# A width-31 depthwise convolution on TensorE: from 32 channels x 4 shifts to 16 channels x 8 shifts x 2 positions

## What was changed

The convolution's array is used in another way. Even and odd positions are kept apart: `aext` becomes two planes, one for each phase, and `shift` holds, for each of eight 16-channel groups, 16 channels x 4 shifts x 2 phases, so 8 consecutive positions. The 32 columns of a weight block are 16 channels x 2 output positions. A tile still has 32 matmuls (4 tap blocks x 8 groups), each over half the columns. The outputs stand in PSUM with channel and position phase on the partitions; ScalarE writes them to a staging buffer in two passes, and two transfers for each chunk, issued by ScalarE, bring them to `cs` as channels x (phase, position). The readers of `cs` take it in halves. The squares are made from `cs` one chunk later, the LayerNorm sums come later, and the hooks that pace the LayerNorm's work are moved.

The shifting takes 16 transfers for each chunk instead of 4, all on SyncE but for half of the last chunk's, which GpSimd issues. The first group's y stores move from ScalarE's queue to GpSimd's. At the seams, the last six weights have buffers of their own (over `shift1` and `h`); the down projection of the last layer and last group goes tile by tile, with the final norm's squares and sums in between; other down projections and up projections change their order or the place of their sums.

```diff
-        self.shift = [sb("shift0", [128, 4, awid])]
+        self.shift = [sb("shift0", [128, NQ, plane])]
-        self.aful = [sb(f"aext{i}", [128, 3 + awid]) for i in range(2)]
+        self.aext = [sb(f"aext{i}", [128, 2, plane]) for i in range(2)]
...
+def final_down(G, l):
+
+    return G.last and l + 1 == DEPTH
...
+def down_sums(G, l, d, t, kc, left, head):
+
+    if final_down(G, l):
+        return kc == 8 and left > (1 if t.idx == 2 and d > 0 else 0)
...
 def down_units(G, l):
 
-    n = 4 if G.last and l + 1 == DEPTH else 6
-    return [(d, t) for d in range(n) for t in G.tiles] + [(d, t) for t in G.tiles for d in range(n, NCH)]
+    if final_down(G, l):
+        return [(d, t) for t in G.tiles for d in range(NCH)]
+    return [(d, t) for d in range(6) for t in G.tiles] + [(d, t) for t in out_tiles(G) for d in range(6, NCH)]
...
                     for seg in t.segs:
-                        for j in range(CJ):
-                            for q in range(4):
-                                ins = nc.tensor.matmul(cols(K.bank[b][32 * q:32 * q + 32, :], seg), lhsT=w[:, 4 * j + q, :],
-                                                       rhs=ext(r[:, q, :], G, 30, seg, 4 * j), start=(j == 0), stop=(j == CJ - 1))
+                        for j, q in [(j, 4 * h + q) for h in (0, 1) for j in range(CJ) for q in range(4)]:
+                            o, n = (q // 4 * t.n + seg.pc) // 2, seg.n // 2
+                            out = K.bank[b][32 * (q % 4):32 * (q % 4) + 32, o:o + n]
+                            if seg.kind == "P":
+                                rhs = r[:, q, seg.lo // 2 + 4 * j:seg.lo // 2 + 4 * j + n]
+                            else:
+                                out, rhs = out.rearrange("p (s m) -> p s m", m=4), samples(r[:, q, :], G, 4 * j, 4 * j + 4)
+                            ins = nc.tensor.matmul(out, lhsT=w[:, NQ * j + q, :], rhs=rhs, start=(j == 0), stop=(j == CJ - 1))
...
-def shifted(queue, landed, key, K, G, c):
-
-    wid = 30 + G.pw + (NSEQ * 38 if G.has_s else 0)
-    for q in range(4):
-        queue.dma_start(out=K.shift[c % 2][:, q, 0:wid],
-                        in_=starts(K.aful[c % 2][32 * q:32 * q + 32, 0:wid])).then_inc(landed.hit(key), 16)
+def shifted(queue, landed, key, K, G, c, phases):
+
+    wid = PP + G.pw // 2 + (NSEQ * PS if G.has_s else 0) - 3
+    for h in phases:
+        for q in range(NQ):
+            queue.dma_start(out=K.shift[c % 2][64 * h:64 * h + 64, q, 0:wid],
+                            in_=starts(K.aext[c % 2][16 * q:16 * q + 16, h, 0:wid])).then_inc(landed.hit(key), 16)
...
             def conv_out(c):
+                v = staged(K, G, c)
...
                 for t in G.tiles:
                     i = (g, l, c, t.idx)
                     act.wait_ge(S["cv"], i)
-                    nc.scalar.activation(out=K.cs[:, c, t.lo:t.lo + t.n], in_=K.bank[bk.get(("cv",) + i, 0)][:, 0:t.n], func=AF.Identity,
-                                         bias=K.vecs[:, c, V_CB + l:V_CB + l + 1]).then_inc(S["cs"].hit(i), 1)
+                    for h in (0, 1):
+                        ins = nc.scalar.activation(out=v[:, h, t.lo // 2:(t.lo + t.n) // 2], in_=halves(K.bank[bk.get(("cv",) + i, 0)][:, 0:t.n])[:, h, :],
+                                                   func=AF.Identity, bias=K.vecs[:, c, V_CB + 2 * l + h:V_CB + 2 * l + h + 1])
+                    ins.then_inc(S["cs"].hit(i), 1)
+                act.wait_ge(S["cs"], (g, l, c, G.end))
+                for h in (0, 1):
+                    nc.scalar.dma_start(out=K.cs[64 * h:64 * h + 64, c, 0:G.tg], in_=v[:, h, :]).then_inc(K.cgr[c % 2].hit((g, l, c)), 16)
...
+        if (kind, q) == ("wp", 2):
...
+            shifted(P_, S["rinp"], (g, l), K, GROUPS[g], NCH - 1, (1,))
...
+        if g > 0 and l == 0:
+            for ti, k in STORES_AFTER.get((kind, q), ()):
+                t = GROUPS[g - 1].tiles[ti]
+                pool.wait_ge(S["yf"], (g - 1, ti, 2 * k + 1))
+                P_.dma_start(out=pair(K.ap["y"], GROUPS[g - 1], t, k), in_=K.x[:, 2 * k:2 * k + 2, t.lo:t.lo + t.n]
+                             ).then_inc(K.yold[ti].hit(k), 16)
...
-                shifted(nc.sync, K.rin[c % 2], (g, l, c), K, G, c)
+                shifted(nc.sync, K.rin[c % 2], (g, l, c), K, G, c, (0, 1) if c < NCH - 1 else (0,))
```

More of the change, by code:

```diff
@@ L23 @@
 CW = 31
-CJ = 8
+CJ = 4
+NQ = 8
+PP = 15
+PS = 19
 PWIN = (2, 4, 8, 16)
@@ L146, in __init__ @@
         self.vecs = sb("vecs", [128, NCH, NVEC], F32)
-        self.cw = [sb(f"cw{l}", [128, NCH, CJ * 4], F32) for l in range(DEPTH)]
-        self.mask = sb("mask", [128, 32])
+        self.cw = [sb(f"cw{l}", [128, NCH, CJ * NQ * 2]) for l in range(DEPTH)]
+        self.mask = sb("mask", [128, 16])
         self.fw = [sb(f"fw{l}", [128, 2 * NF, 3], F32) for l in range(DEPTH)]
@@ L201, in __init__ @@
         self.et = sb("et", [128, 16], F32)
-        self.aful = [sb(f"aext{i}", [128, 3 + awid]) for i in range(2)]
-        self.dcv = [sb(f"dcv{i}", [128, CJ * 4, 32]) for i in range(2)]
-        self.aext = [b[:, 3:] for b in self.aful]
+        self.aext = [sb(f"aext{i}", [128, 2, plane]) for i in range(2)]
+        self.dcv = [sb(f"dcv{i}", [128, CJ * NQ, 32]) for i in range(2)]
         was = old.s if old else {}
@@ L224, in __init__ @@
         self.plan = weight_plan(a)
+        v = self.shift[1][:].rearrange("p q n -> p (q n)")
+        held = [v[:, 2048 * k:2048 * k + 2048] for k in range(3)]
+        v = self.hx[:].rearrange("p c n -> p (c n)")
+        held += [v[:, 2048 * k:2048 * k + 2048] for k in range(3)]
+        self.held = [b.rearrange("p (c n) -> p c n", n=256) for b in held]
         self.wi = {tag: i for i, (tag, _, _) in enumerate(self.plan)}
@@ L254, in weight_plan, with home, slot @@
     return plan
+def home(K, i):
+    n = len(K.plan) - NHELD
+    return i % NSLOT if i < n else NSLOT + i - n
+def slot(K, i):
+    n = home(K, i)
+    return K.wslot[n] if n < NSLOT else K.held[n - NSLOT]
 def xcols(G, t):
@@ L274, in ext, with samples, halves, phased @@
     return sview(t, G, H)[:, :, H - back:H - back + DSEQ]
+def samples(p, G, lo, hi):
+    o = PP + G.pw // 2
+    if len(p.shape) == 2:
+        return p[:, o:o + NSEQ * PS].rearrange("p (s w) -> p s w", w=PS)[:, :, lo:hi]
+    return p[:, :, o:o + NSEQ * PS].rearrange("p h (s w) -> p h s w", w=PS)[:, :, :, lo:hi]
+def halves(b):
+    return b.rearrange("p (a m) -> p a m", a=2)
+def phased(cs, G, c, t):
+    return halves(cs[:, c, 0:G.tg])[:, :, t.lo // 2:(t.lo + t.n) // 2]
+def staged(K, G, c):
+    v = (K.hw if (c % 2 == 0 if G.first else c < NCH - 1) else K.sconv)[:].rearrange("p c n -> p (c n)")
+    return halves(v[:, 0:G.tg])
 def cols(b, seg):
@@ L365, in out_norms, with up_first @@
     return []
+def up_first(G):
+    return [(t, (0, 1)) for t in G.tiles[:2]] + [(t, (f,)) for t in G.tiles[2:] for f in (0, 1)]
 def up_units(G):
     return [(f, t) for t in G.tiles for f in (0, 1)] + [(f, t) for f in range(2, NF) for t in G.tiles]
-def down_units(G, l):
-    n = 4 if G.last and l + 1 == DEPTH else 6
-    return [(d, t) for d in range(n) for t in G.tiles] + [(d, t) for t in G.tiles for d in range(n, NCH)]
-STAT_HOOKS = {2: (2, 3), 3: (2, 4)}
-APPLY_HOOKS = {2: (6, 7, 8, 9, 10, 11, 12, 13, 14, 15, 16, 16, 17, 18, 19, 20),
-               3: (9, 10, 12, 13, 14, 15, 16, 18, 19, 20, 21, 22, 23, 24, 25, 26, 27, 27, 28, 28, 29, 29, 30, 30)}
+def final_down(G, l):
[3 more added lines that the diff above has]
+        return kc == 8 and left > (1 if t.idx == 2 and d > 0 else 0)
+    if t.idx == 2:
+        return kc == 8 and d == NCH - 1
+    if head.idx == 2:
+        return (kc == 16 and left > 4) if d == 6 else kc == 8
+    return kc == 8
+def down_units(G, l):
+    if final_down(G, l):
+        return [(d, t) for t in G.tiles for d in range(NCH)]
+    return [(d, t) for d in range(6) for t in G.tiles] + [(d, t) for t in out_tiles(G) for d in range(6, NCH)]
+STAT_HOOKS = {2: (4, 5), 3: (5, 7)}
+APPLY_HOOKS = {2: (8, 9, 10, 11, 12, 13, 14, 15, 15, 16, 16, 17, 18, 18, 19, 20),
+               3: (12, 13, 14, 15, 16, 18, 19, 20, 20, 21, 22, 24, 25, 25, 26, 26, 27, 27, 28, 28, 29, 29, 30, 30)}
 AHEAD = 2
@@ L407, in conv_chunks, with last_sums, last_squares @@
     return (1, 2) if c == 3 else (c - 1,)
-def sums_chunk(G, c):
-    return c - 3 if not close(G) or c == 3 else c - 2
+def last_sums(G, u):
+    return ({0: (6,), 4: (7,)} if close(G) else {0: (5,), 3: (6,), 5: (7,)}).get(u, ())
+def last_squares(G, u):
+    return ({0: (6,), 3: (7,)} if close(G) else {2: (6,), 3: (7,)}).get(u, ())
 def ahead_unit(t):
@@ L576, in ln_sums @@
                     for half in (0, 1):
-                        src = K.cs[:, c, t.lo:t.lo + t.n] if half == 0 else (K.sq + K.sqx)[sq_slot(K, ("ln", g, l, t.idx, c))][:, 0:t.n]
-                        ins = nc.tensor.matmul(K.bank[7][64 * half:64 * half + 32, 0:t.n], lhsT=K.onesD[:, 0:32], rhs=src,
```

(83 more changed lines are left out.)

100 lines of the change are left out of this document (58 added, 42 removed).

## What the kernel has to compute

```python
def causal_dwconv(u, prev, w):      # w: (31, C), last tap on the current row
    ext = jnp.concatenate([prev.astype(u.dtype), u], axis=1)
    y = lax.conv_general_dilated(ext, w.astype(ext.dtype)[:, None, :], window_strides=(1,),
        padding="VALID", dimension_numbers=("NWC", "WIO", "NWC"), feature_group_count=u.shape[-1])
    return y, ext[:, ext.shape[1] - (w.shape[0] - 1):]

h = rmsnorm(x, norm1_g)
z = h @ w_in                        # za, zg, zp, gate_a, gate_b, 1024 columns each
a = za * jax.nn.sigmoid(zg)
a, new_conv = causal_dwconv(a, prev_conv, conv_dw)
a = layernorm(a + conv_b, ln_g, ln_b)
a = jax.nn.silu(a) @ w_conv_out
p, new_pool = multiscale_pool(zp, prev_pool, pos0)      # then one small product per channel group
m = jax.nn.sigmoid(gate_a) * a + jax.nn.sigmoid(gate_b) * p
x = x + m @ w_out
h2 = rmsnorm(x, norm2_g)
up, new_ffn = causal_dwconv(h2 @ w_up, prev_ffn, ffn_dw)     # width 3
v, g = up[..., :D_FF], up[..., D_FF:]
x = x + (jax.nn.gelu(g) * v) @ w_down
# after two layers: y = rmsnorm(x, final_g)
```

## Where the time went without the edit

| | before |
|---|---|
| time, median of the runs | 2114.78 us |
| time of the profiled execution | 2114.17 us |
| span of its slowest core | 2113.1 us (cores 2105.8 to 2113.1) |
| TensorE busy | 2048.2 us (97%) |
| VectorE busy | 1262.7 us (60%) |
| ScalarE busy | 884.7 us (42%) |
| GpSimd busy | 394.6 us (19%) |
| DMA packets, bytes | 78627, 215.88 MB |
| chain of work that ended last | PE 87%, DMA 6%, DVE 2%, SPq 2% |
| mean granted TensorE clock of that core | 0.992 |

### One profiled run, no edit

How to read it: one execution, slowest core, us unless ns; L and a number is a source line. 1 busy time by engine, 2 the same in 40 slices (tenths; PEclk the granted TensorE clock), 3 DMA queues, 4 the chain that set the end, 5 groups by cost and what they waited for, 6 DMA issues and landing times.

```text
span 2113.1 us, 39321 instructions; the slowest of 8 cores (2105.8 to 2113.1 us)
## 1 busy us (share of the span) xinstructions
PE 2048.2 (97%) x13352; PEld 1014.0 (48%) x13352; DVE 1262.7 (60%) x2351; ACT 884.7 (42%) x1831; POOL 394.6 (19%) x534
## 2 busy tenths in 40 slices
PE   6999999999999999999999999999999999999996
PEld 2444444444444444444554555555545545555553
DVE  3557487724647487734755658884256474788813
ACT  3335255512344255442345236662133452566612
POOL 1000034410000034400000004442000000144410
PEclk9999999999999999999999999999999999999998
DMA  7745544445655534456987435344379554263345
GB/s 156 155 100 99 84 71 79 78 73 101 142 109 100 88 66 81 81 136 130 217 193 165 83 61 90 68 68 78 58 137 191 105 107 81 50 108 61 62 80 95
DMA packets 78627, 215.88 MB, mean 102 GB/s; under 512 B 10496, under 2 KB 28672, under 8 KB 78080
## 3 DMA queue, kind: packets, MB, share of 16 engines
q0 software_dynamic: 39456, 133.71, 38.0%
q1 hardware_dynamic: 34624, 71.29, 13.6%
q10 hardware_dynamic: 4352, 8.36, 1.2%
HBM read 284.79 MB, written 16.78 MB: 143 GB/s over the span
## 4 chain that ended last, share of the span: by engine, by line
PE 87%; DMA 6%; DVE 2%; SPq 2%; issue 1%; ACT 1%; POOL 0%; DVEq 0%; ACTq 0%; POOLq 0%
PE bank L482 33%; PE bank L666 31%; PE bank L709 15%; PE bank L556 4%; DMA shift<-aext 3%; PE bank L518 2%; DMA wslot<-w_in 2%; PE bank L471 2%; SPq L740 2%; DVE h L1023 1%; DMA lnab<-lns 0%; PE bank L573 0%; DMA x<-tokens 0%; DVE x L1023 0%; ACT sg L785 0%
## 5 line engine op out<-in xcount | busy, mean ns | idle before, releaser
L666 PE MATMUL bank<-h,wslot 128*128 128x512 bf16 x2816 | 615.7, 379 | 0.0
L482 PE MATMUL bank<-h,wslot 128*128 128x510 bf16 (+1 forms) x2976 | 580.4, 347 | 3.8 <-DVE pm L1280 2.0
L666 PEld LDWEIGHTS bank<-h,wslot 128*128 128x128 bf16 x2816 | 274.1, 98 | 323.7 <-issue 0.6
L482 PEld LDWEIGHTS bank<-h,wslot 128*128 128x128 bf16 x2976 | 267.6, 97 | 290.8 <-issue 15.3
L1331 DVE SCALAR_TENSOR_TENSOR accg<-bank,fw,accg 128x510 f32<-128x510 f32 (+1 forms) x440 | 293.6, 667 | 100.9 <-ACT accg L973 100.8
L709 PE MATMUL bank<-act,wslot 128*128 128x510 bf16 (+1 forms) x1760 | 339.6, 348 | 0.0
L1422 POOL TENSOR_TENSOR act<-acc,gl 128x510 bf16<-128x510 f32 (+1 forms) x220 | 246.3, 1120 | 395.9 <-ACT gl L953 350.0
L1331 DVE SCALAR_TENSOR_TENSOR acc<-bank,fw,acc 128x510 f32<-128x510 f32 (+1 forms) x440 | 292.6, 665 | 11.0 <-ACT acc L973 10.3
L756 ACT ACTIVATE sq<-x 128x510 bf16<-128x510 f32 (+1 forms) x181 | 99.0, 560 | 351.7 <-DVE x L1353 252.3
L785 ACT ACTIVATE sg<-bank 128x510 f32<-128x510 f32 (+1 forms) x240 | 125.7, 532 | 282.4 <-PE bank L482 216.0
L709 PEld LDWEIGHTS bank<-act,wslot 128*128 128x128 bf16 x1760 | 160.7, 98 | 159.7
(11 more groups left out here) (112 smaller groups left out, 1515.3 us busy)
## 6 DMA issues: line engine op xcount, KB each, us to landing
wslot<-w_up POOLq DMA_DIRECT2D x88, 512.0 KB, 6.8
wslot<-w_in POOLq DMA_DIRECT2D x80, 512.0 KB, 9.1
shift<-aext SPq DMA_DIRECT2D x64, 420.5 KB, 8.2
shift<-aext SPq DMA_DIRECT2D x64, 262.5 KB, 4.6
wslot<-w_down POOLq DMA_DIRECT2D x32, 512.0 KB, 7.9
wslot<-w_conv_out POOLq DMA_DIRECT2D x16, 512.0 KB, 8.9
wslot<-w_out POOLq DMA_DIRECT2D x16, 512.0 KB, 6.9
wslot<-w_down POOLq DMA_DIRECT2D x16, 384.0 KB, 10.2
```

The lines of the kernel that those rows point to most:

```text
L482: ins = nc.tensor.matmul(K.bank[b][:, 0:t.n], lhsT=w[:, kc, 128 * cc:128 * (cc + 1)], rhs=src[:, kc, t.lo:t.lo + t.n], start=(kc == 0), st ...
L666: return nc.tensor.matmul(K.bank[b][:, 0:2 + t.n if one else 10 * NWIN], lhsT=w[:, kc, 128 * cc:128 * (cc + 1)], rhs=rhs, start=(kc == 0), ...
```

## On the chip

Run time went up by 3.5%.

| | before | after |
|---|---|---|
| time, median of the runs | 2115.73 us | 2195.17 us |
| ratio after to before | | 1.0354, 95% interval 1.0327 to 1.0382 |
| span of the profiled execution's slowest core | 2113.1 us | 2187.4 us |
| TensorE busy | 2048.2 us (97%) | 2016.3 us (92%) |
| ScalarE busy | 884.7 us | 893.5 us |

The change made the kernel 3.5% slower. The span grew by 74.3 us although TensorE has 31.9 us less to do: its idle time went from 64.9 us (span less busy) to 171.1 us, by 106.2 us.

What follows compares the result with a forecast made beforehand. The prediction took TensorE, busy 97% of the span, to bound the kernel where the change acts. It summed 15 (first group) + 30 (second group) + 5 (last norm) = 50 us saved, giving 2064 us, range 2038 to 2098.

Steps and rivals of the forecast that it cites:

- TensorE's own work: Convolution: 32 matmuls of a tile stream half the columns, saving 29 us over the first group's 16 chunks, 30 us in the second.
- the queue may set the pace, so I count half of its 29 us: First group's steps of about 12.4 us: the transfer queue, not TensorE, may set the pace, so only 15 us was booked.
- Issue time: Shift transfers: 16 on one queue at an estimated 0.4 to 0.54 us each, 6.4 to 8.6 us for a chunk.
- Landing: Shift transfers of a chunk: 5 us to land, within 13 to 15 us that include gate, product and issuing.
- The second group's steps are longer and should keep theirs: Second token group's convolution: its longer steps were to keep the whole saving of 30 us.
- The last norm under the last down projection: Kernel's end: hiding the last norm saves an estimated 5 us of the 16 us between last matmul and end.
- The returned outputs, off the path: Convolution outputs: added transfers and a second ScalarE pass, claimed off the path with ScalarE at 42% busy.
- The strongest way to the other side: DMA engines fill, landing grows 3 us in each of 32 chunks, waits of about 100 us, 2160 us; slower given 0.07.

## Looking back

### Why the prediction was wrong

It said 2064 us, 2.4% faster, with 2038 to 2098 as range; the kernel took 2195.17 us and is 3.5% slower (ratio 1.0354, 1.0327 to 1.0382).

The main cause: the shifted copies that feed the convolution now leave as 16 transfers from one queue, and arrive after TensorE is ready for them. Most issues take SyncE 0.58 us and 0.04 us of gap, so a chunk takes 9.9 us to send or more; at the first group's chunk 2 the last issue started 11.40 us after the first, where it had been 2.66. TensorE's waits for these transfers rose from 9.0 to 88.6 us, and 75 of them stand at six places: chunk 2 of the first group's two stages and the last chunk of all four. The kernel before, with nothing changed but its four transfers cut into sixteen (0.69 us to issue each), took 2283.74 us, 7.8% longer: the issues alone can make a loss of this kind. With half of them given to GpSimd, and all bytes kept, the waits fell to 57.3 us and the time to 2165.94 us. The price of a late issue depends on the weight loads beside it: with those cut to an eighth in the projections (stale weights in use), the changed kernel had a span of 2124.1 us, against 2103.3 us of the kernel before with the same cut, so a loss of 20.8 us instead of 74.3. With both, the light loads and half of the issues on GpSimd, the waits fell to 26.5 us: at chunk 2 of the first group none is left, and 23.4 us stand at the last chunks. What the change itself added to the DMA engines, 8.9 MB and packets of half the size, was not taken away alone and stays open.

Point by point:

- **TensorE's own work: right.** Halved columns were to save 1.81 us in a chunk of the first token group and 1.9 us in one of the second. Measured without a pause ahead: 3.62 to 1.94 us, and 4.38 to 2.54 us, 1.68 and 1.84 us saved. Over 32 chunks that is 56 us of the 59 that were forecast. In total the convolution's busy time fell only by 43.7 us (131.9 to 88.2): where it comes after a long wait, it runs at the lower of TensorE's two levels. After the 18.95 us wait the granted clock was 0.50 (1.2 GHz) and the chunk took 3.48 us; at 109.8 us, with projections right ahead, it was 1.00 (2.4 GHz) and 1.94 us. The Trainium skill, "TensorE: Matmul & The Clock Gate", Part 1, gives these two levels, 1.2 GHz after idling and 2.4 GHz when busy; the trace agrees.
- **The step that failed: "the queue may set the pace, so I count half of its 29 us".** The prediction set a path of 13 to 15 us, from TensorE's last projection to the landing of the shift, against a step of 12.4 us from chunk to chunk, booked half of the first group's gain and all of the second's, and had no term for a wait at a stage's start or end. It held the path against the step where the pipeline is steady; the waits stand where it starts and ends. At the start of each of the first group's stages chunks 0, 1 and 2 stand in line; in the first stage their 48 issues run from 48.66 us without a break. TensorE was through with chunk 1 at 76.81 us, but the last issue for chunk 2 started at 81.49 and landed at 95.63. So it waited 18.95 us for chunk 2, where it had waited 3.54, and 19.41 us in the next stage. At the end of a stage at most about 6 us of projections stand between the last two convolutions; TensorE waited for the last chunk 8.34, 7.56, 10.21 and 10.54 us, where it had waited 0.32, 0.57, 2.22 and 1.32. From first to last convolution the two stages of the first group grew by 20.1 and 22.2 us instead of shrinking by 7 each.
- **Issue time: too low.** 0.4 to 0.54 us was taken because the rows are half as many. The median is 0.58 us, plus 0.04, for 64 rows of about 1 KB, and 0.71 us for the 128 rows of 2 KB before; the shortest took 0.54 us in both. So 6.4 to 8.6 us for a chunk's sixteen issues became 11.40 to the start of the last one at chunk 2. The Trainium skill, "DMA: Bandwidth & Descriptors", section "Issuing engines are not separate DMA queues", says that several issuing engines only save the time to initiate, "which is usually small relative to the DMA itself". With half of the issues on GpSimd the first part agrees, since landing behind weight loads stayed at 14.12 us; the second doesn't hold here, with over 9.9 us of issuing against 3.71 us to land when the weight loads are light.
- **Landing: 5 us was the quiet case.** It was 14.14 us at chunk 2, as it had been before the change (14.74). The kernel before could hide most of it, since its last issue started at 63.49 us and not at 81.49. The trace before showed this landing; the prediction went by one step's 5.84 us instead. At the first stage's last chunk it was 8.78 us.
- **"The second group's steps are longer and should keep theirs": wrong.** Its two stages grew by 11.3 and 13.4 us instead of giving back 30; the waits for the shifts are all at their last chunks, 10.21 and 10.54 us.
- **The last norm under the last down projection: right, and larger.** 7.4 us saved (15.8 to 8.4 us from the last matmul to the end) where 5 were forecast.
- **The returned outputs, off the path: right as far as the waits tell.** ScalarE is busy 8.8 us more, and no large wait of TensorE names their transfers; no run took them away alone.
- **The strongest way to the other side**, landing 3 us later in each of 32 chunks on full DMA engines, waits of about 100 us and 2160 us in all, came near the sum of the waits (88.6 us) by luck. They stood at 12 places, most of them at six; the landing at chunk 2 was no longer than before (14.14 against 14.74 us), and a good part was the queue in front of the engines.

The balance in spans: TensorE 31.9 us less busy, 106.2 us more idle, of which 96.4 in front of the convolution; sum 74.3 us longer.

### What to carry to other kernels

A layout that halves matmul columns by cutting its operands finer must be priced by the number of transfers times the issue time of one, against the step it has shortened itself, and at the places where several chunks start at once and where the last one has no work in front of it, not in the steady middle alone. Moving issues to another engine moves their time too: given to ScalarE they took away nearly all waits for data, and the kernel got slower still (2351.19 us), with 199.5 us of waits for the squares that stood behind them in order.

### What the runs showed of the hardware that was not expected

- An issue on SyncE took 0.58 us in the median for 64 rows of 1 KB and 0.71 us for 128 rows of 2 KB, the shortest 0.54 us for both; pieces with 8 source channels took 0.69 us. Half the rows cut the median by a fifth and the shortest not at all.
- Issues on ScalarE (8 in 5.96 us) cost no less than on SyncE, and GpSimd's 8 took 4.07 us.
- With full weight loads the same shift landed 14.14 us after the start of its last issue, with light ones 3.71 us.
